# Two attention heads interleaved by query chunk, with their projection items spread over both

## The diff under test

`attention_head` becomes `attention_multi`, which runs a list of (head, chunk) segments as one stream of rounds: A0, B0, A1, B1, A2, B2, A3, B3. The items of class M + 1 are handed to the window that begins at segment 2M and covers both heads' chunk M. The number of items per round is the rest of the items over the rest of the window's rounds, rounded up. `z_item` moves from the end of a class to its beginning. The other parts of the kernel stay.

```diff
-    def attention_head(KT, QT, b_K, b_Q, KR, scale, vcol0, is_B, OG, b_OG, pair, bg=None):
-        bg = bg or {}
+    def attention_multi(order, scale, pair, win=None):
+        win = win or {}
         stream = []
-        for M in range(4):
+        seg_groups = []
+        for si_, (hd, M) in enumerate(order):
             groups = slot_blocks(M)
+            seg_groups.append(len(groups))
             for gi, g in enumerate(groups):
-                stream.append((M, g, gi, len(groups)))
+                stream.append((si_, hd, M, g, gi, len(groups)))
+        wstate = {}
+        for s0, items in win.items():
+            tot = seg_groups[s0] + (seg_groups[s0 + 1] if s0 + 1 < len(seg_groups) else 0)
+            wstate[s0] = [list(items), 0, tot, 0]
...
-                cur = (M, g, first, last, pi)
-                items = bg.get(M, [])
-                rem = len(items) - bgpos[M]
-                if rem > 0:
-                    k = -(-rem // (ng_ - gi))
-                    for it in items[bgpos[M]:bgpos[M] + k]:
-                        it()
-                    bgpos[M] += k
+                cur = (sg, hd, M, g, first, last, pi)
+                s0 = sg - (sg % 2)
+                if s0 in wstate:
+                    w = wstate[s0]
+                    rem = len(w[0]) - w[1]
+                    left = w[2] - w[3]
+                    if rem > 0:
+                        k = -(-rem // max(left, 1))
+                        for it in w[0][w[1]:w[1] + k]:
+                            it()
+                        w[1] += k
+                    w[3] += 1
...
-    def run_pair(items_of, attn_A, attn_B):
+    def run_pair(items_of, hA_, hB_, scale, pair, all_upfront=False):
         for it in items_of(0, False):
             it()
-        bg = {M: items_of(M + 1, True) for M in range(4)}
-        attn_A(bg)
-        attn_B()
+        if all_upfront:
...
+        else:
+            win = {0: items_of(1, True), 2: items_of(2, True), 4: items_of(3, True), 6: items_of(4, True)}
+        order = [(hA_, 0), (hB_, 0), (hA_, 1), (hB_, 1), (hA_, 2), (hB_, 2), (hA_, 3), (hB_, 3)]
+        attention_multi(order, scale, pair, win)
...
         its.append(qq(c))
         if c >= 1:
-            its.append(z_item(c - 1, WBIG[0], b_W[0], instream))
+            its.insert(0, z_item(c - 1, WBIG[0], b_W[0], instream))
         return its
```

More of the change, by code:

```diff
@@ L556, in slot_blocks @@
         return groups
-    def attention_head(KT, QT, b_K, b_Q, KR, scale, vcol0, is_B, OG, b_OG, pair, bg=None):
-        bg = bg or {}
+    def attention_multi(order, scale, pair, win=None):
+        win = win or {}
         stream = []
-        for M in range(4):
+        seg_groups = []
+        for si_, (hd, M) in enumerate(order):
             groups = slot_blocks(M)
+            seg_groups.append(len(groups))
             for gi, g in enumerate(groups):
-                stream.append((M, g, gi, len(groups)))
+                stream.append((si_, hd, M, g, gi, len(groups)))
[3 more added lines that the diff above has]
+            wstate[s0] = [list(items), 0, tot, 0]
         pend = None
         oslot = {}
-        bgpos = {M: 0 for M in range(4)}
         for idx in range(len(stream) + 1):
             if idx < len(stream):
-                M, g, gi, ng_ = stream[idx]
+                sg, hd, M, g, gi, ng_ = stream[idx]
                 first = gi == 0
@@ L573, in attention_head @@
                 if first:
-                    oslot[M] = op_i[0] % 2
+                    oslot[sg] = op_i[0] % 2
                     op_i[0] += 1
@@ L579, in attention_head @@
                 qoff = g[0][2]
+                KT, QT, KR = hd["KT"], hd["QT"], hd["KR"]
                 for j, (blk, n_, qoff_, diag) in enumerate(g):
@@ L582, in attention_head @@
                                                 start=True, stop=(not diag)),
-                         reads=[b_K[kcls(blk)], b_Q[M]], writes=[b_ST[si]], partial=(j > 0))
+                         reads=[hd["b_K"][kcls(blk)], hd["b_Q"][M]], writes=[b_ST[si]], partial=(j > 0))
                     if diag:
@@ L602, in attention_head @@
             if pend is not None:
-                M, g, first, last, pi = pend
-                o = oslot[M]
+                sg, hd, M, g, first, last, pi = pend
+                o = oslot[sg]
                 n = g[0][1]
                 qoff = g[0][2]
+                vcol0 = hd["vcol0"]
                 for j, (blk, n_, qoff_, diag) in enumerate(g):
@@ L611, in attention_head @@
                 if last:
-                    if not is_B:
+                    if not hd["is_B"]:
                         orow, drow = slice(0, 64), slice(64, 128)
@@ L615, in attention_head @@
                         orow, drow = slice(64, 128), slice(0, 64)
+                    OG = hd["OG"]
                     S.op(DVE, lambda e: e.reciprocal(out=RT[drow, :], in_=OP[o][drow, :]), reads=[b_OP[o]], writes=[buf("RT")])
@@ L619, in attention_head @@
                     S.op(DVE, lambda e: e.tensor_tensor(out=OG[orow, pair, M * 512:(M + 1) * 512], in0=TMP[orow, :], in1=SZ[orow, M * 512:(M + 1) * 512], op=ALU.mult),
-                         reads=[buf("TMPn"), b_SZ[M]], writes=[b_OG], partial=True)
+                         reads=[buf("TMPn"), b_SZ[M]], writes=[hd["b_OG"]], partial=True)
             pend = cur
@@ L642, in build_program @@
     VG_OF = {0: [0, 4, 8], 1: [12, 16], 2: [20, 24], 3: [28, 32]}
-    def run_pair(items_of, attn_A, attn_B):
+    def run_pair(items_of, hA_, hB_, scale, pair, all_upfront=False):
         for it in items_of(0, False):
             it()
-        bg = {M: items_of(M + 1, True) for M in range(4)}
-        attn_A(bg)
-        attn_B()
+        if all_upfront:
+            for c in range(1, 5):
+                for it in items_of(c, False):
+                    it()
+            win = {}
+        else:
+            win = {0: items_of(1, True), 2: items_of(2, True), 4: items_of(3, True), 6: items_of(4, True)}
+        order = [(hA_, 0), (hB_, 0), (hA_, 1), (hB_, 1), (hA_, 2), (hB_, 2), (hA_, 3), (hB_, 3)]
+        attention_multi(order, scale, pair, win)
     w_ukv_h = w_ukv.rearrange("k (h c) -> k h c", h=16)
@@ L743, in build_program @@
         load_w_in_cols(WBIG[0], b_W[0], O_ZM + pair * 128)
[L744 to L748, removed]
-                    it()
[L750 to L765, removed]
+        hdA = dict(KT=KA, QT=QA, b_K=b_KA, b_Q=b_QA, KR=96, vcol0=0, is_B=False, OG=OGA, b_OG=b_OGA)
+        hdB = dict(KT=KB, QT=QB, b_K=b_KB, b_Q=b_QB, KR=96, vcol0=64, is_B=True, OG=OGA, b_OG=b_OGA)
+        if debug and pair == 0:
+            for c in range(0, 5):
+                for it in mla_items(c, False):
+                    it()
+            S.dma(SP, dbg["KA"][0:96, :], KA[0:96, :], reads=b_KA)
+            S.dma(SP, dbg["QA"][0:96, :], QA[0:96, :], reads=b_QA)
+            S.dma(SP, dbg["VP"], VP[:, :, :].rearrange("p b c -> p (b c)"), reads=b_VP + [b_VPones])
+            if stop <= 4:
+                attention_multi([(hdA, 0), (hdA, 1), (hdA, 2), (hdA, 3)], MLA_SCALE, pair)
+                S.dma(SP, dbg["OGA"][0:64, 0:NOWN], OGA[0:64, 0, :], reads=[b_OGA])
+                return finalize()
+            order = [(hdA, 0), (hdB, 0), (hdA, 1), (hdB, 1), (hdA, 2), (hdB, 2), (hdA, 3), (hdB, 3)]
+            attention_multi(order, MLA_SCALE, pair)
+        else:
+            run_pair(mla_items, hdA, hdB, MLA_SCALE, pair)
     if debug:
@@ L898, in build_program @@
         S.dma(SP, QB[64:68, :], TK[64 + 4 * hB:64 + 4 * hB + 4, 0:NOWN], reads=[b_TK], writes=b_QB, partial=True)
[L900 to L906, removed]
+        hdA = dict(KT=KA, QT=QA, b_K=b_KA, b_Q=b_QA, KR=68, vcol0=0, is_B=False, OG=OGB, b_OG=b_OGB)
+        hdB = dict(KT=KB, QT=QB, b_K=b_KB, b_Q=b_QB, KR=68, vcol0=64, is_B=True, OG=OGB, b_OG=b_OGB)
+        run_pair(fox_items, hdA, hdB, FOX_SCALE, pair)
     if debug:
```

## The program it belongs to

```python
u = rmsnorm(h, pre_norm_g[l])
proj = u @ w_in[l]          # cq, ckv, k_pe, z_mla, fq, fk, fv, f_logit, z_fox, gate_a, gate_b
q = (rmsnorm(cq, ...) @ w_uq[l]).reshape(...)          # 64 nope + 32 rope per head
kv = (rmsnorm(ckv, ...) @ w_ukv[l]).reshape(...)       # 64 key + 64 value per head
o_mla = causal_block_attention(q_m, k_m, v_mla, MLA_SCALE)
y_mla = (o_mla * jax.nn.silu(z_mla)) @ w_br_mla[l]
cum = jnp.cumsum(log_sigmoid(f_logit + fox_forget_b[l]), axis=-1)
o_fox = causal_block_attention(fox_heads(fq), fox_heads(fk), fox_heads(fv), FOX_SCALE, cum)
y_fox = (o_fox * jax.nn.silu(z_fox)) @ w_br_fox[l]
mixed = (sigmoid(gate_a) * y_mla + sigmoid(gate_b) * y_fox) @ w_out[l]
h = h + rmsnorm(mixed, post_norm_g[l])
```

## Where the time went without the edit

| what | value |
|---|---|
| time, median of runs | 2871.0 us |
| profiled execution, its own time | 2867.83 us |
| its span, slowest core (all cores 2846.3 to 2866.1) | 2866.1 us |
| TensorE matmul busy | 2180.1 us (76%) |
| ScalarE busy | 1425.4 us (50%) |
| VectorE busy | 1249.7 us (44%) |
| exponentials (L590) | 1169.4 us |
| score matmuls (L581), value matmuls (L608) | 762.5 us, 759.0 us |
| reciprocals (L616) | 429.4 us, 128 of them |
| chain that ended last | PE 55%, ACT 19%, DVE 14%, issue 8% |

### Profiler output for the unedited kernel

One profiled execution on the slowest core, in us unless ns is written; L12 is line 12 of the kernel. 1 busy time (PEld: TensorE's weight loads), 2 busy tenths in 40 slices (PEclk: granted clock), 3 DMA queues, 4 the chain that ended last, 5 costly groups with the idle time before them and its releaser, 6 DMA issues.

```text
span 2866.1 us, 35076 instructions; the slowest of 8 cores (2846.3 to 2866.1 us)
## 1 busy us (share of the span) xinstructions
PE 2180.1 (76%) x11901; PEld 996.0 (35%) x11901; DVE 1249.7 (44%) x1724; ACT 1425.4 (50%) x1947; POOL 292.7 (10%) x402
## 2 busy tenths in 40 slices
PE   3657777777677767775888888888888888697964
PEld 1332222223232223232534343434344444243421
DVE  3755464545555554543434343434444444221211
ACT  2653746465556556563464646464656555411111
POOL 1441010101010101000000000000000000011433
PEclk9887989898999889897999999999999999898998
DMA  3321010101010101001101010101010100145323
GB/s 82 126 62 8 4 7 1 7 1 7 1 7 1 7 1 7 1 1 17 16 2 15 2 16 2 16 2 15 3 16 2 16 2 1 15 39 64 38 103 132
DMA packets 111995, 61.86 MB, mean 22 GB/s; under 512 B 99792, under 2 KB 103120, under 8 KB 111760
## 3 DMA queue, kind: packets, MB, share of 16 engines
q0 software_dynamic: 101056, 23.44, 9.2%
q1 hardware_dynamic: 10768, 36.18, 3.9%
HBM read 73.84 MB, written 8.39 MB: 29 GB/s over the span
## 4 chain that ended last, share of the span: by engine, by line
PE 55%; ACT 19%; DVE 14%; issue 8%; POOL 1%; DMA 1%; ACTq 0%; DVEq 0%; SPq 0%; POOLq 0%
ACT ARENA L590 17%; PE OP L608 15%; PE ST L581 11%; DVE RT L616 5%; DVE ARENA L321 4%; PE PJ L630 4%; PE PJ L846 3%; PE PJ L861 3%; PE ST L979 2%; PE ST L948 2%; PE PJ L873 2%; PE ST L951 2%; PE OP L948 2%; PE PJ L951 2%; PE PJ L449 1%
## 5 line engine op out<-in xcount | busy, mean ns | idle before, releaser
L590 ACT ACTIVATE ARENA<-ST 128x1024 bf16<-128x1024 f32 (+3 forms) x1408 | 1169.4, 867 | 758.4 <-PE ST L581 484.7
L608 PE MATMUL OP<-ARENA 128*128 128x512 bf16 (+3 forms) x2688 | 759.0, 361 | 251.3 <-ACT ARENA L590 250.3
L581 PE MATMUL ST<-ARENA 96*128 96x512 bf16 (+7 forms) x2688 | 762.5, 363 | 26.9 <-DVE ARENA L715 11.3
L616 DVE RECIPROCAL RT<-OP 64x512 f32<-64x512 f32 x128 | 429.4, 3355 | 633.1 <-PE OP L608 631.8
L608 PEld LDWEIGHTS OP<-ARENA 128*128 128x128 bf16 x2688 | 199.0, 98 | 642.2 <-issue 597.7
L321 DVE CAST ARENA<-PJ 64x512 bf16<-64x512 f32 (+3 forms) x536 | 281.4, 543 | 264.2 <-PE PJ L873 67.1
L581 PEld LDWEIGHTS ST<-ARENA 96*128 96x128 bf16 (+1 forms) x2688 | 263.5, 100 | 300.6 <-issue 75.6
L633 DVE SCALAR_TENSOR_TENSOR ARENA<-TH,PJ 128x512 bf16<-128x512 f32 x64 | 44.0, 688 | 234.1 <-ACT TH L632 154.7
L861 PE MATMUL PJ<-WBIG,uT 128*128 128x128 bf16 x1728 | 111.9, 225 | 37.7 <-DVE ARENA L321 37.7
L148 POOL DMA_DIRECT2D WBIG<-w_in x48 | 42.5, 887 | 953.1 <-PE PJ L846 464.0
L630 PE MATMUL PJ<-uT,WBIG 128*128 128x512 bf16 x512 | 134.1, 409 | 0.0
(11 more groups left out here) (187 smaller groups left out, 1836.7 us busy)
## 6 DMA issues: line engine op xcount, KB each, us to landing
OGAf<-xl SPq DMA_DIRECT2D x37, 512.0 KB
WBIG<-w_in POOLq DMA_DIRECT2D x48, 256.0 KB, 4.2
out<-ARENA SPq DMA_DIRECT2D x16, 512.0 KB
ARENA<-xl SPq DMA_DIRECT2D x12, 512.0 KB
WBIG<-w_bra POOLq DMA_DIRECT2D x8, 256.0 KB, 4.5
OGAf<-w_out POOLq DMA_DIRECT2D x2, 1024.0 KB, 14.5
TKreg<-w_brf POOLq DMA_DIRECT2D x8, 256.0 KB, 4.7
TKreg<-w_in POOLq DMA_DIRECT2D x8, 256.0 KB, 5.4
```

The lines of the kernel that those rows point to most:

```text
L581: S.op(PE, lambda e: e.matmul(ST[si][:, j, 0:n], lhsT=KT[0:KR, blk * 128:(blk + 1) * 128], rhs=QT[0:KR, M * 512 + qoff:(M + 1) * 512], sta ...
L590: S.op(ACT, lambda e: e.activation(out=PT[pi][:, 0:ng, 0:n], in_=ST[si][:, 0:ng, 0:n], func=AF.Exp, scale=float(scale)), reads=[b_ST[si]], ...
L608: S.op(PE, lambda e: e.matmul(OP[o][:, qoff:512], lhsT=VP[:, blk, vcol0:vcol0 + 128], rhs=PT[pi][:, j, 0:n], start=(first and j == 0), sto ...
L616: S.op(DVE, lambda e: e.reciprocal(out=RT[drow, :], in_=OP[o][drow, :]), reads=[b_OP[o]], writes=[buf("RT")])
```

## Measured

The kernel now needs 1.7% less time.

The kernel takes 2823.29 us in the median of its runs, against 2871.66 us for the kernel before: a ratio of 0.9834, 95% interval 0.9823 to 0.9845, or about 48 us less, which is within 2%.

The account below looks back on a forecast made before the run. ScalarE was taken to pace heads without projection work, VectorE loaded MLA stretches, TensorE forget pairs. Small gains of 1 to 2.5 us a pair, about 26 us, gave 2871 - 26 = 2845 us, 8 in 10 between 2795 and 2880.

Parts of the forecast that it names:

- That it does not spread: Attention windows: one item in each of the first six rounds, then none; the doubled window only adds empty rounds behind.
- the wait behind the reciprocal: Loaded MLA chunks: a 3.36 us reciprocal still falls among a window's items; gaps like 6.29 us before an exponential mostly stay.
- The sum of 26 us: Small gains in the attention pairs, estimated at 1 to 2.5 us a pair, about 26 us in all.
- six rounds instead of five for the items of chunk 0: Window 0: six items in six rounds instead of five, one of the small gains within the 26 us.
- the gate item's new place: Gate item no longer follows the query item, whose VectorE work held ScalarE for 1.40 us; part of the 26 us.
- The price of all stalls: Projection work in first heads: 18 us extra per MLA pair, about 16 per forget pair, 272 us over 16 pairs.
- The local limits: Loaded stretches: VectorE limits MLA pairs, 35.03 of 48 us busy; TensorE limits forget pairs, 40.72 of 46 us.
- The rival, one more stretch at a lowered clock per pair: Stalls separated by free rounds lower the clock: 3 us a pair, 48 us, giving 2919 us; slower had chance 0.06.

## Looking back

### Why the prediction was right, and what it missed

The measured 2823 us lie within the predicted 2795 to 2880 us, and within 2% of the kernel before, as was held most likely. But the main cause of the gain was not in the prediction. It is not the spreading of the work either. It is that the two heads of a pair became one stream, whose pipeline no longer runs empty at the change of heads. The kernel with that part alone, heads and items in their old order, took 0.9901 of the time before (0.9875 to 0.9927), about 28 of the 48 us; by the times of the chunks in the traces, each measured from its first exponential to the next chunk's, it is 26.6 of 43 us. Of these, 11.8 us are the stop itself: the idle time of ScalarE ahead of head B's first exponential fell from 1.06 to 0.27 us in a forget pair. Another 9.3 us are a stretch at half clock behind the stop, in the first two chunks of head B: 30 of 64 forget pairs had it before, 2 of 64 in the unbroken stream. The shares depend on the order in which the parts were put in: a kernel whose heads alternate but still stop at each change was not run, and since B0 and B1 no longer follow A3 in the changed kernel, the alternation might have removed these 9.3 us too.

- **That it does not spread: right.** The prediction held that the doubled window only adds empty rounds, since the code places one item in each of the first six rounds. After the change chunks 1 and 2 of both heads together take 30.17 and 38.34 us in MLA pairs, where they took 29.80 and 38.95 us. With the items placed evenly over the window they take 22.63 and 30.56 us, and the kernel 0.9296 of the time before.
- **That the wait behind the reciprocal stays: right.** A reciprocal takes 3.36 us; the second head's now stands where the first head's stood, and the fourth round of a loaded chunk still opens a gap of 6.18 us before an exponential. The Trainium skill, "VectorE: DVE Perf Modes", section "First, the fixed hardware budget", says that the reciprocal runs as an iterative divide with a repeat count of 8. The trace agrees in kind: a multiply of the same 64x512 fp32 tile takes 0.69 us, about a fifth.
- **The sum of 26 us: in the range by luck, since it came from the wrong terms.** It was put down to six rounds instead of five for the items of chunk 0 and to the gate item's new place. Chunk 0 did fall by 25 us when the items got six rounds, but chunk 1 gave 20.6 us of that back; by the traces the reciprocal of A0 came later and met the items of A1, which no run tested. Net, the two terms brought 4.8 and 2.4 us by the chunk times, and the alternation of the heads 9.3 us; these three small steps lie within each other's intervals in the timed runs, so only their sum, about 20 us between the ratios 0.9901 and 0.9834, is sure.
- **What was missing.** The stop between the heads stood in no term. The old function ended with the value products of its last round before the next head's first scores were issued; the merged stream has that end only once a pair. This is in the code of the change, and the 1.06 us idle was in the trace.
- **The price of all stalls was too low.** The prediction put 272 us on what spreading could win, since it took a stretch of 48 us for the first three chunks of head A in an MLA pair and 46 us in a forget pair. Cut at the first exponential of each chunk, the MLA stretch is 56.7 us (779.1 to 835.8 us), and the mean of all forget pairs is 58.2 us. Chunks 0 to 2 of both heads take 85.3 us in an MLA pair and 87.3 us in a forget pair, against 2 x 27.9 us without items: about 490 us in all. Even placement won some 200 us of it.
- **The local limits were not limits.** VectorE was named for the MLA pairs and TensorE for the forget pairs, from busy shares of whole stretches. With the same work placed evenly, chunk 2 of both heads takes 30.56 us and not 38.34 in MLA pairs, 31.61 us and not 38.70 in forget pairs: what held them was where the items stood.
- **The rival, one more stretch at a lowered clock per pair: did not come.** Time at half clock fell from 470 to 372 us.

The fall of the clock in head B came behind a stretch in which TensorE was busy 4.25 of 6.80 us, its longest idle time 1.10 us; over all 30 pairs the longest idle time in the 12 us ahead of the fall was 1.10 to 1.31 us. The Trainium skill, "TensorE: Matmul & The Clock Gate", section "A second HAM failure mode: psum-queue depth-cycling", tells of a kernel that cycles through PSUM banks, in which short idle times between groups of matmuls come often enough to make the clock swing between its two levels. This trace agrees in part: in 30 pairs the clock fell with short idle times alone, but in the other 34 and in all 64 MLA pairs, which have the same stop, it did not. That the stop has a part in the fall is shown by its removal alone; what else it takes stays open.

### What to carry to other kernels

A software pipeline that is flushed at the end of a function stops at every call, here for 0.7 to 0.8 us, and a lowered clock can follow, here in 30 of 64 forget pairs and in no MLA pair; carry the pending step across heads. If background work is to be spread over a window, look at what the placing rule does: the rest over the remaining rounds, rounded up, puts one item in each of the first rounds and none in the others when there are fewer items than rounds. Before a price is put on stalls, cut the trace where the work changes, not at round numbers.

### What was not expected of the hardware

A stop of about 0.8 us was followed by up to 10.2 us at half clock, in which 29 matmuls were done where 46 were done at full clock. The same stop in the MLA pairs was followed by none. With the items spread evenly the forget pairs' attention on cores 0 to 3 had no time at half clock at all (4.48 us a pair after the change, 9.65 us before).
